# Reordering two attention stages and one transposition of a two-block transformer kernel

**Profiler page.** One profiled execution on the slowest core, in us unless ns is written; L12 is line 12 of the kernel. 1 busy time (PEld: TensorE's weight loads), 2 busy tenths in 40 slices (PEclk: granted clock), 3 DMA queues, 4 the chain that ended last, 5 costly groups with the idle time before them and its releaser, 6 DMA issues.

```text
span 2931.4 us, 34964 instructions
## 1 busy us (share of the span) xinstructions
PE 2588.3 (88%) x12817; PEld 2187.3 (75%) x12817; DVE 2000.9 (68%) x4322; ACT 1096.2 (37%) x2272; POOL 418.7 (14%) x325
## 2 busy tenths in 40 slices
PE   4898679877867899999999999999999798978887
PEld 3555357877767899999999999788887586644445
DVE  5666569887988899999998776444443346655543
ACT  3435333345545333333333333322222324334432
POOL 0110000000212222244444340000000000000000
PEclk8999789989989999999999999999999899999999
DMA  6220252344768999988997774132332123000001
GB/s 231 92 83 1 92 188 87 106 150 167 255 215 306 325 316 321 319 295 308 313 313 269 256 268 158 51 101 94 94 101 93 52 98 101 30 8 15 15 15 43
DMA packets 174682, 464.94 MB, mean 159 GB/s; under 512 B 14512, under 2 KB 77488, under 8 KB 172592
## 3 DMA queue, kind: packets, MB, share of 16 engines
q1 hardware_dynamic: 122096, 284.43, 29.3%
q0 software_dynamic: 36864, 134.23, 12.7%
q10 hardware_dynamic: 15552, 44.05, 4.0%
HBM read 425.95 MB, written 36.70 MB: 158 GB/s over the span
## 4 chain that ended last, share of the span: by engine, by line
PE 69%; DVE 21%; ACT 5%; DMA 3%; issue 3%; ACTq 0%; DVEq 0%; SPq 0%
PE banks L735 58%; PE banks L849 3%; DVE weights_r L1136 2%; DVE act_f L1386 2%; DVE small L1274 1%; PE banks L778 1%; DVE root_mem L1381 1%; PE banks L1086 1%; DMA ring_mem<-in_ada_w 1%; ACT arena L1761 1%; DVE arena L1488 1%; DVE arena_r L1136 1%; DVE arena L1477 1%; PE banks L940 1%; DVE arena L1282 1%
## 5 line engine op out<-in xcount | busy, mean ns | idle before, releaser
L735 PE MATMUL banks<-act_r,weights_r 128*128 128x512 f32 (+1 forms) x6408 | 1367.6, 373 | 96.9 <-DVE weights_r L1136 59.4
L735 PEld LDWEIGHTS banks<-act_r,weights_r 128*128 128x128 f32 x6408 | 1185.6, 193 | 255.2 <-issue 71.0
L1136 DVE TENSOR_TENSOR weights_r<-ring_mem,weights_r 128x512 fp32r<-128x512 f32 x597 | 398.7, 711 | 358.6 <-ACT weights_r L1722 358.0
L735 PE MATMUL banks<-arena_r 128*128 128x384 f32 x3072 | 549.3, 337 | 15.3 <-DVE arena_r L1136 15.3
L735 PEld LDWEIGHTS banks<-arena_r 128*128 128x128 f32 x3072 | 534.9, 188 | 24.6 <-DVE arena_r L1136 21.7
L1722 ACT ACTIVATE weights_r<-ring_mem 128x512 fp32r<-128x512 f32 x597 | 340.5, 620 | 325.5 <-PE banks L735 302.9
L1722 ACT ACTIVATE arena_r<-arena 128x512 fp32r<-128x512 f32 x272 | 151.1, 619 | 210.1 <-PE banks L735 208.4
L1761 ACT ACTIVATE arena<-banks 128x512 f32<-128x512 f32 (+3 forms) x260 | 134.7, 531 | 217.2 <-PE banks L735 109.9
L1136 DVE TENSOR_TENSOR arena_r<-arena,arena_r 128x512 fp32r<-128x512 f32 x272 | 182.5, 729 | 19.2 <-ACT arena_r L1722 16.3
L1541 DVE SCALAR_TENSOR_TENSOR res<-banks,mod,res 128x384 f32<-128x384 f32 x256 | 144.7, 617 | 67.6 <-PE banks L735 67.5
L1274 DVE TENSOR_REDUCE small<-banks 128x1 f32<-128x128 f32 (+3 forms) x176 | 84.4, 485 | 117.9 <-PE banks L1087 107.5
(11 more groups left out here) (217 smaller groups left out, 2718.4 us busy)
## 6 DMA issues: line engine op xcount, KB each, us to landing
ring_mem<-in_peer_u SPq DMA_DIRECT2D x128, 512.0 KB, 6.5
arena<-in_peer_v SPq DMA_DIRECT2D x128, 512.0 KB, 5.4
ring_mem<-in_a_w_in SPq DMA_DIRECT2D x64, 512.0 KB, 3.5
ring_mem<-in_ada_w SPq DMA_DIRECT2D x48, 512.0 KB, 4.9
gates_scratch<-arena ACTq DMA_DIRECT2D x12, 2048.0 KB, 7.4
arena<-gates_scratch SPq DMA_DIRECT2D x32, 768.0 KB, 11.3
gelus_scratch<-arena ACTq DMA_DIRECT2D x48, 192.0 KB, 1.9
sq_mem<-gelus_scratch ACTq DMA_DIRECT2D x48, 192.0 KB, 5.9
```

Of the source, the lines that this page charges most:

```text
L735: last = e.matmul(out_, a, b, start=start and n == 0, stop=stop and n == len(pairs) - 1)
L1136: last = e.tensor_tensor(lo, src[:, piece], hi.bitcast(F32), ALU.subtract)
```

**Timings so far.**

| what | us |
|---|---|
| median of 3 runs (2936.28 to 2941.94) | 2937.0 |
| profiled execution, its own time | 2933.23 |
| its span | 2931.4 |
| TensorE (PE) busy | 2588.3 (88%) |
| VectorE (DVE) busy | 2000.9 (68%) |
| ScalarE (ACT) busy | 1096.2 (37%) |
| first attention | about 231 to 331 |
| gates | about 540 to 980 |
| second attention | about 2515 to 2853 |
| from 231 to 331: ScalarE's exponentials (L1821) waiting for transposes (L844) | 20.9 in 6 waits |

**Reference program.**

```python
# first block: 4 MLA heads (one softmax map) and 4 differential heads (two maps)
out_m = causal_attention((q_m,), (k_m,), (1.0,), v_m, MLA_QK ** -0.5)
out_d = causal_attention((qd[:, :, 0], qd[:, :, 1]), (kd[:, :, 0], kd[:, :, 1]),
                         (1.0, -lam), vd, DIFF_DQK ** -0.5)
out_d = rms_norm(out_d, diff_subln_g[l]) * (1.0 - lambda_init)
x = x + g1 * (concat(out_m, out_d) @ w_out[l])

# PEER: each token picks 16 of 128 x 128 experts per head, gates g = softmax(fv)
fv, fpos = lax.top_k(cand, PEER_TOPK)
eidx = jnp.take_along_axis(cidx, fpos, axis=-1)
a = jax.nn.gelu(jnp.einsum('ted,td->te', u_tab[eidx], hb))
y = jnp.einsum('te,ted->td', g * a, v_tab[eidx])

# second block: 16 heads; compressed, selected and window branches, gated
return g[..., 0:1] * o_c + g[..., 1:2] * o_s + g[..., 2:3] * o_w
y = o.reshape(B, S, ATTN_D) * jax.nn.silu(z)
```

**Patch.** First attention's task list takes block by block a differential and an MLA head in turn; each kind then has one buffer of transposed probabilities instead of both kinds sharing two. At the gates, the transposition of the picked list becomes a step of its own ("turn"), behind the next block's candidate sums and their stashes. In second attention the transposition and its copy move from stage 2 to stage 3, the value product to stage 4, the output gate z to stage 5, and TensorE runs stages 0 and 4 of a round first.

```diff
-ATTEND_TASKS = [(h, qb, 4 if qb < TB - 1 else 5 if h < MLA_H else 8) for h in range(MLA_H + DIFF_H) for qb in range(TB)]
+ATTEND_TASKS = [(h, qb, 4 if qb < TB - 1 else 5 if h < MLA_H else 8) for i in range(DIFF_H) for qb in range(TB)
+                for h in (MLA_H + i, i)]
@@ gate_steps
         if tb + 1 < TB:
             yield from sums(tb + 1)
+        if tb:
+            yield ("turn", tb)
@@ nsa_depth
             if task[0] in ("meet", "turn"):
-                return 3 if task[0] == "meet" else 2
-            return 4 if task[1:] == (1, TB - 1, 1) else 3
+                return 2
+            return 4 if task[2:] != (TB - 1, 1) else 6 if task[1] else 5
@@ tensor_program
-                    values(b, lambda kb: v[:, kb, hd * P:(hd + 1) * P], turned_mem[:, h % 2],
+                    values(b, lambda kb: v[:, kb, hd * P:(hd + 1) * P], turned_mem[:, h // MLA_H],
...
-                elif step[0] == "pick" and step[2] == 1 and step[1]:
+                elif step[0] == "turn":
                     tb = step[1]
                     b = bank(("gij", tb), ("gij_copy", (tb, 2)))
...
-            for t, s in skew([nsa_depth(x) for x in NSA_TASKS]):
+            for t, s in skew([nsa_depth(x) for x in NSA_TASKS], order=(0, 4)):
...
-                elif s == 2:
+                elif s == 3:
                     w.wait_ge(*at("probs", key))
                     b = bank(("turn", key), (("turn_copy_v", "turn_copy_a")[br], key))
...
-                    if (qb, br) != (TB - 1, 1):
-                        continue
+                elif s == 4:
                     b = bank(("nsa", c), ("gated_z", c), hold=True) if j == 0 else bank_of(("nsa", c))
...
-                elif s == 3:
+                elif s == 5:
                     n = first["b_z"] + c
@@ vector_program (scalar_program's copies change alike)
-                        copy_turned((h, qb), turned_mem[:, h % 2], qb, [("mixed", h - 2)] if h > 1 else [])
+                        copy_turned((h, qb), turned_mem[:, h // MLA_H], qb, [("mixed", h - 1)] if h % MLA_H else [])
...
-                elif s == 2:
+                elif s == 3:
                     if br == 0:
                         copy_turned(key, turned2_mem[:, 0], qb, out_before(c, j))
-                else:
+                elif s == 5:
                     weights_to(first["b_z"] + c + AHEAD + 1)
@@ scalar_program
-                elif st_[0] == "pick" and st_[1]:
+                elif st_[0] == "turn":
...
-                elif s == 2 and br == 1:
+                elif s == 3 and br == 1:
                     copy_turned(key, turned2_mem[:, 1], qb, out_before(c, j))
-                elif s == 3:
+                elif s == 5:
                     weights_to(first["b_z"] + c + AHEAD + 1)
```

More of the change, by code:

```diff
@@ L651, in sync_program @@
             weights_to(first["w_out"] + AHEAD + 1)
+            w.wait_ge(*at("mixed", MLA_H - 1))
             w.wait_ge(*at("mixed", MLA_H + DIFF_H - 1))
@@ L1316, in vector_program @@
                     head_norm(("sub", h), bank_of(("mixed", h)), P, spans["subln"], whole_mem[:, h % 2, :],
-                              ("lo", (("mix", h - 2), 0))).then_inc(*up("mix_norm", h))
+                              *([("lo", (("mix", h - 2), 0))] if h - 2 >= MLA_H else [])).then_inc(*up("mix_norm", h))
                     low_half(("mix", h), whole_mem[:, h % 2, :], act_hl[h])
```

**Estimate beforehand.** In second attention neither engine is full; TensorE's idle time, 6.6 us per chunk, 53 us over eight, was the ceiling. Terms of 19, 6 and 4 us sum to 29 us off 2937 us: 2908 us, range 2890 to 2926.

**Effect.** Change in run time: -0.6%.

The changed kernel takes 2919.69 us (median of 6 runs, 2914.98 to 2924.03) against 2937.6 us for the kernel before (6 runs): ratio 0.994, 95% interval 0.9928 to 0.9952. The profiled execution took 2914.98 us; its span is 2913.2 us.

What follows compares the result with a forecast made beforehand.

Steps and rivals of the forecast that it cites:

- 19 us from second attention: Second attention: VectorE does about one block's normalising and one maximum during each value product; 1.2 us per half-chunk, 16 of them.
- 6 us from first attention: First attention: alternating two-map with one-map heads gives four blocks of slack for three and mixes loads; 6 us faster.
- 4 us from the gates: Gates: stashes fill TensorE's 12.07 us hole at the picked list; two blocks, about 2 us each net, 4 us.
- The forecast's caution: Second attention: after about 1.6 us VectorE waits for transposes behind the value product; some gain returns as later transposition.
- the price set against it: Gates: the list's turning comes late for the spreads; gain about 2 us net per block, in two blocks.
- The route to a slower kernel that the forecast named: Single turned buffers and VectorE's copy add 1 us per half-chunk, late turning 4 us to three token blocks: 2965 us.

**Why the prediction was right in its total, wrong in one of three terms and off in size in the others.**

The forecast was 2908 us, 2890 to 2926, as a sum of 19 us from second attention, 6 us from first attention and 4 us from the gates. The kernel takes 2919.7 us, 17.9 us less than before. By the medians of the runs, second attention gave 13.3 us and the gates 9.7 us, and first attention took back 5.1 us.

**The main cause of the gain is second attention, as forecast.** The forecast was that VectorE would have a block's normalising and a maximum to do during each value product, for 1.2 us in each of 16 half-chunks (one head each), 19 us. With this part of the change alone, the kernel took 2921.7 us against 2935.0 us, 13.3 us less. In the traces the stage went from 339.7 to 321.3 us with the whole change and to 321.1 us with its part alone. VectorE's waits for TensorE's scores and transpositions fell from 108.4 to 93.0 us there. With the transposition put back one round and only the value product left a round later, the stage took 322.2 us and the kernel 2916.2 us, 18.8 us less than before: it is the value product's place that counts. The size was somewhat too large. Where the granted clock was 1.00 before and after, a chunk of two heads fell from 39.70 to 38.05 us, 0.8 us a head and not 1.2. That the 18.4 us of the traces come so close to 19 owes something to the granted clock of the two executions. The forecast's caution also came true: VectorE stands 5.31 us at the copy of a transposition that queues behind the product, so most of the old 6.61 us is still there.

**The gates were mis-sized: 4 us forecast, 10.5 us in the traces, 9.7 us between two kernels** (2921.7 us without their part, 2912.0 us with it, first attention in its old order in both). The mechanism was right: stashes fill the time in which TensorE stood 12.07 us for the picked list, and weights come free in time for VectorE. Of the 2.22 and 3.22 us that VectorE stood for weights in a token block, the forecast kept 2 us net. Both waits went, and the block went from 38.2 us (start of its picking to its first spread) to 33.1 us; the block before it fell by as much, from 37.7 to 32.7 us. Over the stage VectorE's waits for weights fell from 45.9 to 33.1 us. Wrong was the price set against it, that the list, turned late, would hold up the spreads; that wait is 0.37 us, as TensorE had run three stashes ahead and was free when the list was due.

**First attention went the other way: 6 us faster forecast, about 5 us slower measured.** With its order put back the kernel gained 23.0 us and not 17.9, and up to the output projection the traces show 108.9 us in the old order and 113.5 us alternating. The step that failed was to lay TensorE's 21 us of idle time there on the two score maps that use up six probability slots, and so to expect that alternating would fill it. ScalarE's wait at those slots did go, from 20.9 to 3.1 us, but its copies then waited 13.6 us for the same transposes, and nothing was gained. What makes the alternation slow is the norm behind each two-map head. It holds ScalarE about 4 us between two table loads, with VectorE's part behind it, while exponentials and copies for all heads queue after it in program order. With that norm left out, the body of the stage, up to its last value product, differs by only 1.0 us between the two orders (80.3 us alternating, 79.3 us in sequence); with it, it is 100.2 us alternating and 92.9 to 93.9 us in sequence. Alternating, three of the four norms fall among blocks that still need exponentials; in sequence only two do. The table loads show it: 4 for the root and 3 for the exponentials, against 3 and 2. One more norm in the way, at 6.6 to 7.3 us each, accounts for the difference. That the norm as a whole is the cause is shown; that it acts through ScalarE's place in the queue is read from the traces, and its parts were not tried one by one. An idea that failed on the way: that two value products in neighbouring rounds starve VectorE. With them four rounds apart the kernel took 2925.3 us and gained only 9.7 us, as the copies for one kind now met the other kind's norm and TensorE waited 6 us for them.

The Trainium skill, in the page "ScalarE: Activation LUTs", section "Table sets: the hidden batching unit", says to group activations by table set. This case agrees in direction: the order with two loads fewer (5 against 7, of 1.283 us each) is the faster; how much of the difference is the loads is not shown.

The route to a slower kernel that the forecast named (VectorE's copy behind the product, the late list) was real in its waits and wrong in their sizes. That the total lay in the range is in part luck: second attention gave 5.7 us less than forecast and the gates 5.7 us more, which cancel, and the 11.1 us that first attention fell short fitted into the range.

**What to carry to other kernels.**

In a loop whose engines run in order, put the long product of one head a round behind its last input and behind the next scores: the engine that sets the pace then has work while the product runs. Before mixing two kinds of work to fill idle time, find which instruction ends that idle time; a side chain that occupies an engine in order (here a norm between two table loads) holds up whatever is mixed in with it. Count how often such a chain falls among work that still needs the engine, and prefer the order in which it falls at the end.

**What the runs showed of the hardware.**

The granted clock differs from one execution to another where the instructions are the same. The last value product of first attention took 2.40 us in the kernel before, at a granted clock of 1.00, and 4.62 us with the same order and the other two parts in place, at 0.50, after waits of 0.78 us in both: full speed (2.4 GHz) and half (1.2 GHz). In the kernel before, TensorE was busy 32.2 of the 33 us from 231 us, at a mean granted clock of 1.00, and 20.6 of the 33 us from 298 us, at 0.84. Unchanged first attention is 105.8 us long in one trace (up to its last value product at a mean granted clock of 0.91) and 109 us in two others (0.88), so differences of 3 us in that stage are not readable from one trace.

A table load costs ScalarE 1.283 us each time, with the next instruction 0.02 us behind it. The Trainium skill's page "ScalarE activation tables: per-element evaluation and per-set limits", section "What a function is on this engine", has the same 1283 ns.
